# State-space heads: exponent rows a slot further ahead, position biases added in PSUM by ScalarE

**Profile.** The page is one execution under the profiler, slowest core; times in us unless marked ns, Lnnn a source line. Parts: engine busy times, 40 slices in busy tenths (PEclk is TensorE's granted clock), DMA queues, the critical chain, the costliest instruction groups (busy, mean ns, idle before and its releaser), DMA issues.

```text
span 2595.3 us, 37635 instructions
## 1 busy us (share of the span) xinstructions
PE 2540.2 (98%) x14236; PEld 2129.8 (82%) x14236; DVE 1513.0 (58%) x2181; ACT 1111.3 (43%) x1674; POOL 1500.5 (58%) x1736
## 2 busy tenths in 40 slices
PE   7999999999999999999999999999999999999997
PEld 3888777678998877778998877999887777999886
DVE  7888667537665058738665047667128656667125
ACT  6323323535344244445344246435234466435234
POOL 1334377558886544237886545988544315988543
PEclk9999999999999999999999999999999999999998
DMA  7112111222223222012223222323222102223221
GB/s 301 70 58 97 52 45 41 81 98 90 106 98 106 92 93 74 33 66 90 106 98 106 90 105 75 106 104 106 97 89 80 66 29 80 106 105 106 98 98 73
DMA packets 63843, 234.59 MB, mean 90 GB/s; under 512 B 7360, under 2 KB 8000, under 8 KB 63168
## 3 DMA queue, kind: packets, MB, share of 16 engines
q1 hardware_dynamic: 61616, 223.06, 24.1%
q10 hardware_dynamic: 2064, 9.26, 1.0%
HBM read 230.00 MB, written 2.10 MB: 89 GB/s over the span
## 4 chain that ended last, share of the span: by engine, by line
PE 90%; DVE 5%; issue 1%; POOL 1%; ACT 1%; DMA 1%; SPq 0%; ACTq 0%; DVEq 0%; POOLq 0%
PE banks L2187 16%; PE banks L2177 16%; PE banks L2178 16%; PE banks L2206 7%; PE banks L2208 7%; PE banks L2207 7%; PE banks L2609 2%; PE banks L2615 2%; PE banks L2610 2%; PE banks L2305 1%; POOL wlo L495 1%; PE banks L2395 1%; DVE banks L1268 1%; PE banks L2729 1%; PE banks L2678 1%
## 5 line engine op out<-in xcount | busy, mean ns | idle before, releaser
L495 POOL TENSOR_TENSOR wlo<-raw,whi 128x256 fp32r<-128x256 f32 x1168 | 924.9, 825 | 974.9 <-ACT whi L606 974.7
L606 ACT ACTIVATE whi<-raw 128x1024 fp32r<-128x1024 f32 (+1 forms) x396 | 394.2, 998 | 395.2 <-PE banks L2187 250.8
L2177 PE MATMUL banks<-xhi,whi 128*128 128x512 f32 x1088 | 429.3, 395 | 2.6 <-DVE z L2068 2.6
L2178 PE MATMUL banks<-xhi,wlo 128*128 128x512 f32 x1088 | 423.9, 390 | 0.0
L2187 PE MATMUL banks<-xlo,whi 128*128 128x512 f32 x1120 | 409.9, 394 | 2.2 <-DVE xlo L1276 2.2
L1240 DVE TENSOR_TENSOR sq_sum<-sq_sum,tmp 128x512 f32<-128x512 f32 x52 | 36.9, 709 | 428.4 <-ACT tmp L638 428.4
L2187 PE MATMUL banks<-act_lo,whi 128*128 128x512 f32 x704 | 273.9, 389 | 0.0
L2187 PEld LDWEIGHTS banks<-xlo,whi 128*128 128x128 f32 x1120 | 209.0, 188 | 52.0 <-DVE xlo L1276 5.2
L2177 PEld LDWEIGHTS banks<-xhi,whi 128*128 128x128 f32 x1088 | 204.3, 188 | 49.7 <-DVE z L2068 3.5
L2178 PEld LDWEIGHTS banks<-xhi,wlo 128*128 128x128 f32 x1088 | 204.4, 188 | 43.2 <-issue 1.9
L1990 DVE TENSOR_TENSOR w_sums_lo<-w_sums,w_sums_hi 128x1024 fp32r<-128x1024 f32 x104 | 151.8, 1459 | 108.9 <-ACT w_sums_hi L617 108.9
(11 more groups left out here) (498 smaller groups left out, 6040.9 us busy)
## 6 DMA issues: line engine op xcount, KB each, us to landing
raw<-in_stream SPq DMA_DIRECT2D x396, 512.0 KB, 3.2
ada_raw<-in_stream SPq DMA_DIRECT2D x24, 512.0 KB, 7.4
h<-in_x ACTq DMA_DIRECT2D x2, 2048.0 KB, 8.8
out<-h SPq DMA_DIRECT2D x4, 512.0 KB, 2.6
ctx_raw<-in_ctx ACTq DMA_DIRECT2D x1, 1024.0 KB, 13.4
dft_t<-in_dft_t ACTq DMA_DIRECT2D x1, 1024.0 KB, 4.7
ple_raw<-in_ple ACTq DMA_DIRECT2D x2, 512.0 KB, 3.1
mixpar<-in_mixpar ACTq DMA_DIRECT2D x2, 384.0 KB, 3.1
```

The lines of the kernel that those rows point to most:

```text
L495: piece = pool.tensor_tensor(wlo[:, i, s], raw[:, i, s], whi[:, i, s].bitcast(F32), ALU.subtract)
L606: act.activation(whi[:, u % SLOTS, used], raw[:, u % SLOTS, used], ACT.Copy)\
L2177: pe.matmul(acc[acc_of[t]][:], whi[:, u % SLOTS, i], x_h, start=(k == 0), stop=False, skip_group_check=split)
L2178: pe.matmul(acc[acc_of[t]][:], wlo[:, u % SLOTS, i], x_h, start=False, stop=False, skip_group_check=split)
```

**Timings so far.**

| | before |
|---|---|
| median of 3 runs | 2597.68 us (2595.65 to 2598.26) |
| the profiled execution's own time | 2597.11 us |
| its span | 2595.3 us |
| TensorE busy, whole span | 2540.2 us (98%) |
| ScalarE busy, whole span | 1111.3 us (43%) |
| VectorE busy, whole span | 1513.0 us (58%) |
| GpSimd busy, whole span | 1500.5 us (58%) |

**Task.**

```python
def ssd_chunked(x, dt, A, B, C, h0):
    xc = (x * dt[..., None]).reshape(bsz, nc, CHUNK, g, r, p)
    a = (dt * A).reshape(bsz, nc, CHUNK, g, r).transpose(0, 3, 4, 1, 2)
    a_cum = jnp.cumsum(a, axis=-1)
    lmat = jnp.exp(segsum(a))
    cb = jnp.einsum('bclgn,bcsgn->bgcls', cc, bc)
    y_diag = jnp.einsum('bgcls,bgrcls,bcsgrp->bclgrp', cb, lmat, xc)
    ...
    y_off = jnp.einsum('bclgn,bcgrpn,bgrcl->bclgrp', cc, prev_states, jnp.exp(a_cum))
```

**Modification.** Each row loses its second product (bias rows times pairs of the identity). The biases are turned once to tokens on partitions (four transposes into bank 5 and one copy), and ScalarE adds them in place in PSUM, four chunks for each direction, eight instructions a head. TensorE makes the rows of head v + 2 in slot v instead of v + 1, and VectorE selects ahead of the carry instead of after it. The transfers, the copy and the VectorE step that split the old bias rows are gone.

```diff
-                act.wait_ge(*after("dt_step", ("dt_bias", 0)))
-                for b in range(DT_ROWS // 16):
-                    for e in range(2):
-                        act.dma_start(bias_pieces[e::2, b], dt[3][16 * b:16 * b + 16, 0:SEQ].rearrange("r (i f) -> r i f", f=P))\
-                            .then_inc(ld["masks"], 16)
...
                 for v in range(-6, HEADS):
                     g, j = divmod(v + 6, 6)
+                    if v == -2:
+                        act.wait_ge(*after("dt_turned", 1))
+                        act.activation(bias_tok[:, :, :], bank[5][:, 0:4 * 64].rearrange("p (i r) -> p i r", r=64), ACT.Copy)\
+                            .then_inc(*done("dt_act", "bias"))
...
                     if -1 <= v < 17:
                         head(v + 1)
+                    if -2 <= v < HEADS - 2:
+                        head_bias(v + 2)
...
+            def head_bias(hd):
+
+                act.wait_ge(*after("ssd_rows", hd))
+                if hd == 0:
+                    act.wait_ge(*after("dt_act", "bias"))
+                for r, b in ((hd, 4 + hd % 2), (HEADS + hd, 6)):
+                    for i in range(4):
+                        s = slice(i * P, (i + 1) * P)
+                        biased = act.activation(bank[b][:, s], bank[b][:, s], ACT.Identity, bias=bias_tok[:, i, r:r + 1])
+                biased.then_inc(*done("ssd_biased", hd))
...
-                v.wait_ge(*after("dt_act", "bias"))
-                v.scalar_tensor_tensor(bias_rows[:, :, :], bias_rows[:, :, :].bitcast(F32), table[:, C_LOW:C_LOW + 1],
-                                       bias_pieces[:, :, :], ALU.mult, ALU.add).then_inc(*done("dt_step", ("dt_rows", 0)))
...
                         own_scale(g)
                         weigh(g, 0)
+                    if -1 <= s < HEADS - 1:
+                        select(s + 1)
                     if g < GROUPS and 1 <= j <= 4:
                         carry(g, j - 1)
                     if s == 18:
                         for t in LOW_SLOTS[s]:
                             mix1_low_part(t)
-                    if -1 <= s < HEADS - 1:
-                        select(s + 1)
...
             def select(hd):
-                v.wait_ge(*after("ssd_rows", hd))
+                v.wait_ge(*after("ssd_biased", hd))
...
                         one_row = ident2[:, r:r + 1].broadcast_to([P, P])
-                        pe.matmul(bank[b], one_row, cum_rows[:], start=True, stop=False)
-                        c = r % 16 * 4
-                        mm = pe.matmul(bank[b].rearrange("p (i f) -> p i f", f=P), bias_rows[:, r // 16],
-                                       pairs[:, c:c + 4].unsqueeze(2).broadcast_to([P, 4, P]), start=False, stop=True)
+                        mm = pe.matmul(bank[b], one_row, cum_rows[:], start=True, stop=True)
                     mm.then_inc(*done("ssd_rows", hd))
+
+                def turn_bias():
+
+                    pe.wait_ge(*after("dt_step", ("dt_bias", 0)))
+                    pe.wait_ge(*after("h0", 5))
+                    for i in range(4):
+                        mm = pe.transpose(bank[5][:, i * 64:(i + 1) * 64], dt[3][0:64, i * P:(i + 1) * P], ident[0:64, 0:64])
+                    mm.then_inc(*done("dt_turned", 1))
...
+                    if v == -3:
+                        turn_bias()
                     if v == SUM_SLOTS[0]:
                         group_sum(0)
-                    if -1 <= v < HEADS - 1:
-                        rows(v + 1)
+                    if -2 <= v < HEADS - 2:
+                        rows(v + 2)
```

More of the change, by code:

```diff
@@ L264, in build @@
         ident2 = at("ident2", CONST + 4640, [64], F32R)
-        pairs = at("pairs", CONST + 13 * KB + 1536, [64], F32R)
         masks_f = at("masks_f", DYN + 28 * KB, [len(LEVELS) + 1, P])
@@ L356, in build @@
         cum_rows = at("cum_rows", 46 * KB, [SEQ], F32R)
-        bias_rows = at("bias_rows", CONST + 13 * KB, [DT_ROWS // 16, P], F32R)
-        bias_pieces = at("bias_pieces", DYN + 86 * KB, [DT_ROWS // 16, P])
+        bias_tok = at("bias_tok", CONST + 13 * KB, [4, 64])
         states = at("states", CONST + 7 * KB, [2, GC])
@@ L930, in first_block_act @@
                 high_parts(units_at("in1b", 0) + 2)
-                act.wait_ge(*after("dt_step", ("dt_bias", 0)))
-                for b in range(DT_ROWS // 16):
-                    for e in range(2):
-                        act.dma_start(bias_pieces[e::2, b], dt[3][16 * b:16 * b + 16, 0:SEQ].rearrange("r (i f) -> r i f", f=P))\
-                            .then_inc(ld["masks"], 16)
                 for n in range(2 * GROUPS):
                     g, d = divmod(n, 2)
-                    if n == 6:
-                        act.wait_ge(ld["masks"], 16 * (1 + 2 * (DT_ROWS // 16)))
-                        act.activation(bias_rows[:, :, :], bias_pieces[:, :, :], ACT.Copy).then_inc(*done("dt_act", "bias"))
                     act.wait_ge(*after("state", n))
@@ L966, in first_block_act @@
                     if v == 0:
-                        act.wait_ge(*after("dt_step", ("dt_rows", 0)))
                         act.dma_start(pos[:].bitcast(I32), a["positions"].broadcast_to([P, SEQ])).then_inc(ld["pos"], 16)
@@ L1840, in step_sizes @@
                 v.tensor_tensor(ident2[:], ident[:, 0:64], ident[:, 64:P], ALU.add)
-                v.tensor_tensor(pairs[:], ident[:, 0:P:2], ident[:, 1:P:2], ALU.add)
                 v.wait_ge(*after("dt_act", "cum"))
@@ L2687, in rows @@
                         pe.wait_ge(*after("dt_step", ("cum_rows", 0)))
-                        pe.wait_ge(*after("dt_step", ("dt_rows", 0)))
                         pe.wait_ge(*after("h0", 2 * GROUPS - 1))
```

**Estimate beforehand.** The prediction took TensorE to bound the kernel where the change acts. It summed 2597.7 - 10.6 (products) + 0.8 (transposes) to about 2588 us, letting state waits and earlier rows cancel, and forecast 2587.5 us, range 2582 to 2595.

**After the run.** Change in run time: +0.54%.

| | before | after |
|---|---|---|
| median | 2597.68 us (2595.65 to 2598.26) | 2611.17 us (2607.76 to 2613.78) |
| the profiled execution's span | 2595.3 us | 2609.3 us |
| TensorE busy | 2540.2 us | 2535.4 us |
| ScalarE busy | 1111.3 us | 1159.0 us |

The ratio after to before is 1.0054, 95% interval 1.0041 to 1.0067: about 13.5 us slower. TensorE has less to do and the kernel takes longer.

A forecast was written before the change was run, and what follows sets the result against it.

The forecast's parts named there:

- TensorE's saving, 48 products of 0.22 us, 10.6 us: Bias products leave the 48 rows on TensorE; each costs 0.22 us from start to start, so 10.6 us go.
- this wait: TensorE's weight loads wait 4.2 us for the scan's states; some saved time turns into that wait, cancelled against earlier rows' gain.
- The four transposes, 0.8 us in its sum: Four transposes added per kernel, estimated at 0.5 to 1 us; 0.8 us entered the sum.
- This fits into ScalarE's idle time: ScalarE's 192 additions, 34 us in all, fit its idle time: it is busy 61 of 141 us from 349 to 490.
- The price of an addition, 0.18 us estimated: A ScalarE addition of 128 elements, estimated between copies of 72 (0.13 us) and 384 elements (0.38 us); 1.4 us a head.
- The recurrence of 3.2 us against a slot of nearly 6 us: The loop select, rows, bias, select takes about 3.2 us, against a slot of nearly 6 us.
- The longer lead as a gain of 1 or 2 us: Rows a slot earlier ready exponentials and mixing products sooner, which may cut 1 or 2 us of norm and output waits.
- The way to a slower time, 2604 us: VectorE's select, ahead of the carry, waits for eight additions of 0.3 us or more; late carry costs TensorE; chance slower 0.08.

**Why the prediction was wrong.**

The prediction was 2587.5 us, about 10.6 us less for the TensorE products that go and 0.8 us more for four new transposes. The kernel got slower, 2611.2 us. The main cause: the change put two things on the loop rows, select, rows, which exists because the backward rows of all heads share one bank, and which now runs through three engines. One is eight ScalarE additions a head, 2.15 us; the other is VectorE work of the group start (`own_scale` and `weigh`), ahead of the select. With the select put ahead of that work the kernel took 2604.3 us, and with the additions left out as well, so that the exponents lack their biases, 2590.7 us. So the order costs 6.8 us and the additions 13.6 us, together 20.5 us, against 6.7 us that the rest of the change gains over the 2597.4 us of the kernel before in that run. The kernel before took 2597.0 to 2597.7 us beside these three, and the changed kernel's runs spread over 6 us, so these shares are good to 2 or 3 us, an estimate.

The time of a slot, below, runs from the row product of the slot before to its own. Slots 0, 6 and 12 open a group of six heads (the group starts); the steps from slot 1 to 5, 7 to 11 and 13 to 17 are the slots between the group starts, and those from 17 to 21, beside the output product, the late slots.

- **TensorE's saving, 48 products of 0.22 us, 10.6 us: the count was right, its worth too high.** With the select moved up and no additions the kernel was 6.7 us faster than before. Over the 22 slots measured, 0.44 us each would make 9.7 us, and 6.6 were seen (133.1 to 126.5). The lacking 3.1 us are all in the slots between the group starts, 79.3 to 77.1 us where 74 was due; TensorE's products there wait 2.9 us for the scan's states (0.8 before), its weight loads 4.9 (2.8 before). The prediction named this wait, but cancelled it against a gain around the norm and output parts. The four transposes, 0.8 us in its sum, were 0.5 us of busy time.
- **"This fits into ScalarE's idle time": the step that failed.** The sum therefore gave the additions no time, and they cost 13.6 us. The prediction compared sums, 34 us of additions against 80 us of idle time, and took a mean slot. (ScalarE was free for 51 to 63% of the stretches from 349 to 490 us, more than the third to a half that the prediction read.) In the late slots the additions stand behind a gate function with two table loads and behind the high parts of the output product: those of one head began at 487.74 us, 4.9 us after their rows. The four steps from slot 17 to 21 go from 18.7 to 23.9 us. With two additions a head (1.24 us) they took 21.1 us, with none 16.8: they follow the additions' length.
- **The price of an addition, 0.18 us estimated, was mis-sized.** Eight take 2.15 us; one lasts 359 ns (median), so (2.15 - 0.36) / 7 = 0.255 us from start to start, and 51.5 us busy in all, not 34. The estimate came from copies, and these have no bias tile; that this makes the difference was not tried. The Trainium skill, "ScalarE: Activation LUTs", section "What ACT_TABLE_LOAD costs", says that each operand of one value per partition adds about 93 ns to an instruction, that one with such a bias takes about 280 ns plus 0.833 ns per element, and that neighbours overlap by about 93 ns. By that an addition of 128 elements would be estimated at 387 ns, 294 from start to start; the trace shows 359 and 255, so it agrees in that an addition costs more than the copies suggested, and the measurement is lower.
- **The recurrence of 3.2 us against a slot of nearly 6 us: wrong at the group starts.** It left out what stands ahead of the select in VectorE's order. In slot 6 of the changed kernel the additions ended at 392.54 us and the select started at 397.45, behind work that waits for that slot's product of C and B. The longer lead made the rows need the select of their own slot. The three group starts went from 17.3 to 25.6 us; with the longer lead alone, the biases still added by TensorE, they took 23.6 us and the kernel 2602.1 us, 5.0 more than before; with the select of the changed kernel moved up they took 16.3.
- **The longer lead as a gain of 1 or 2 us: right in the late slots, and outweighed.** The lead alone, without additions on ScalarE, shortens the steps from slot 17 to 21 from 18.7 to 17.5 us. It also hides much of the additions: without it the same additions took the kernel to 2624.5 us.
- **The way to a slower time, 2604 us: the right engines, the wrong wait.** It had the carry of the scan's states late behind the select and 0.3 us an addition. The additions came near, but TensorE lost its time before the rows (15.5 us). It waited only 1.2 us before the state products that need the carry's first step (0.5 before) and 2.0 us before the products that read its states (0.8 before).

Open: why the slots between the group starts take 3.7 us more when the select is moved up. The move gains 9.3 us at the group starts and 3.0 in the slots behind them, 8.6 in the 22 slots and 6.8 in the median of the kernel. TensorE's waits for the states and for GpSimd's products are longer there; whether the stall had only let those two catch up was not tried.

**What to carry to other kernels.**

Idle time on an engine doesn't make work free that moves there. If the work is on a loop through several engines, follow one round of the loop, slot by slot, with everything that stands ahead of each step in its engine's queue. When a producer is moved a slot ahead, look up which slot its own wait now points to: here it was the same slot, behind work of that slot, and the three group starts took 25.6 us for 17.3. Price a small instruction from one with the same operands, not from a copy.

**What the runs showed of the hardware.**

After two of the three stalls at the group starts TensorE was slower for a time. Four stretches of the changed kernel (TensorE, its weight loads, VectorE, ScalarE, GpSimd busy us, granted clock, DMA share, GB/s):

```profile
352.00:356.00 4.00, 2.63 (x12) 1.84 (x10) 2.13 (x4) 2.68 (x7) 1.79 (x3) 1.00 0.18 66
356.00:360.00 4.00, 1.69 (x4) 1.20 (x5) 2.26 (x3) 1.02 (x3) 4.00 (x4) 0.73 0.14 43
360.00:364.00 4.00, 4.00 (x15) 2.83 (x14) 2.25 (x4) 3.97 (x9) 2.80 (x3) 0.84 0.22 88
364.00:368.00 4.00, 4.00 (x30) 2.87 (x29) 3.85 (x4) 3.97 (x9) 2.46 (x2) 1.00 0.00 0
```

TensorE had been idle 3.7 us before the rows at 358.31. The granted clock then fell to 0.73 and 0.84, a mix of the levels 2.4 and 1.2 GHz, and was full again after 364 us. After 2.5 us of idle time before the rows of slot 6 it was 0.85 and 0.72 (396 to 404 us); after 2.6 us before those of slot 12 it stayed at 1.00. The products of a group's first states took 711 and 664 ns in the mean of the three groups instead of 484 and 486. This is part of the 2.2 us lost in slots 1, 7 and 13: the steps into 1 and 7 took 7.0 and 7.3 us (before 6.0 and 5.9), while the one into 13, where the clock stayed at 1.00, took 5.7. The Trainium skill, "TensorE: Matmul & The Clock Gate", section "What's actually happening", says that the array is throttled by default and that activity releases it; the trace agrees with the release, 1.00 again from 364 us while TensorE was busy. So a stall can cost more than its own length. In the late slots the clock fell once more, to 0.57 from 484 to 488 us (1.00 in the kernel before).
